# The last RMSNorm of a two-layer decoder trunk: TensorE adds the last tile's squares, the root's table is loaded ahead, two output tiles are scaled by halves

**Profiler page.** The page is one execution under the profiler, slowest core; times in us unless marked ns, Lnnn a source line. Parts: engine busy times, 40 slices in busy tenths (PEclk is TensorE's granted clock), DMA queues, the critical chain, the costliest instruction groups (busy, mean ns, idle before and its releaser), DMA issues.

```text
span 1937.7 us, 40813 instructions
## 1 busy us (share of the span) xinstructions
PE 1897.4 (98%) x15500; PEld 1870.2 (97%) x15500; DVE 1345.1 (69%) x2498; ACT 1099.2 (57%) x2228; POOL 1093.4 (56%) x811
## 2 busy tenths in 40 slices
PE   5999999999999999999999999999999999999997
PEld 5999999998999999999999999999998999999997
DVE  7976677576574986678578756874865568857774
ACT  4664566635445665566656646664353466645662
POOL 3666566732225666566766656676323366665763
PEclk9999999999999999999999999999999999999998
DMA  4233233331212232322323332324212222233331
GB/s 140 83 104 107 86 104 100 103 116 66 102 55 102 84 106 94 106 94 96 101 83 104 103 99 94 104 96 135 77 56 93 88 88 94 90 112 99 99 107 60
DMA packets 92114, 185.65 MB, mean 96 GB/s; under 512 B 12880, under 2 KB 22768, under 8 KB 91376
## 3 DMA queue, kind: packets, MB, share of 16 engines
q1 hardware_dynamic: 84096, 170.04, 26.7%
q10 hardware_dynamic: 7824, 13.00, 1.9%
HBM read 178.09 MB, written 6.95 MB: 95 GB/s over the span
## 4 chain that ended last, share of the span: by engine, by line
PE 93%; DVE 5%; ACT 1%; issue 1%; DMA 0%; POOLq 0%; POOL 0%; DVEq 0%; ACTq 0%
PE ps L822 57%; PE ps L782 22%; PE ps L831 7%; PE ps L1054 1%; PE ps L1043 1%; PE ps L810 1%; PE ps L1026 1%; DVE h_end L1711 1%; PE ps L1167 0%; DVE h_end L1714 0%; PE ps L802 0%; PE ps L1065 0%; DVE g_buf L2298 0%; DMA x<-xT 0%; DVE x L2360 0%
## 5 line engine op out<-in xcount | busy, mean ns | idle before, releaser
L822 PE MATMUL ps<-rhs,w_hi 128*128 128x272 f32 x4256 | 805.0, 289 | 0.0
L822 PEld LDWEIGHTS ps<-rhs,w_hi 128*128 128x128 f32 x4256 | 669.6, 188 | 0.6 <-DVE ssum L1901 0.5
L822 PE MATMUL ps<-rhs,w_lo 128*128 128x272 f32 x2128 | 614.1, 289 | 0.0
L659 POOL TENSOR_TENSOR w_lo<-w_raw,w_hi 128x512 fp32r<-128x512 f32 x272 | 350.9, 1295 | 248.4 <-ACT w_hi L1323 248.3
L822 PEld LDWEIGHTS ps<-rhs,w_lo 128*128 128x128 f32 x2128 | 402.3, 189 | 0.0
L653 POOL TENSOR_TENSOR w_lo<-w_raw,w_hi 128x1024 fp32r<-128x1024 f32 x80 | 190.9, 2388 | 347.8 <-ACT w_hi L1267 332.7
L822 PE MATMUL ps<-act_c,w_hi 128*128 128x272 f32 x1792 | 354.4, 289 | 1.1 <-DVE h_mid L1752 0.7
L659 POOL TENSOR_TENSOR w_lo<-s_tmp,w_hi 128x512 fp32r<-128x512 f32 x216 | 282.6, 1320 | 32.5 <-ACT w_hi L1323 32.3
L822 PEld LDWEIGHTS ps<-act_c,w_hi 128*128 128x128 f32 x1792 | 287.7, 188 | 1.8 <-DVE h_mid L1752 1.2
L782 PE MATMUL ps<-h_mid,w_hi 128*128 128x272 f32 x1600 | 276.6, 291 | 0.0
L822 PE MATMUL ps<-act_c,w_lo 128*128 128x272 f32 x896 | 258.3, 288 | 0.0
(11 more groups left out here) (291 smaller groups left out, 3161.0 us busy)
## 6 DMA issues: line engine op xcount, KB each, us to landing
w_raw<-stream SPq DMA_DIRECT2D x380, 256.0 KB, 2.9
w_raw<-stream SPq DMA_DIRECT2D x80, 512.0 KB, 3.3
g_buf<-stream SPq DMA_DIRECT2D x52, 256.0 KB, 2.8
pl_raw<-stream SPq DMA_DIRECT2D x64, 192.0 KB, 2.9
x<-xT ACTq DMA_DIRECT2D x8, 272.0 KB, 6.0
y_d<-x SPq DMA_DIRECT2D x8, 272.0 KB, 2.1
s<-s_d ACTq DMA_DIRECT2D x2, 1024.0 KB, 4.9
s_s_d<-s ACTq DMA_DIRECT2D x2, 1024.0 KB, 4.6
```

Of the source, the lines that this page charges most:

```text
L659: pool.tensor_tensor(operand(w_lo, j, half), source(op, s, half), operand(w_hi, j, half).bitcast(F32), ALU.subtract).then_inc(pool_low, 1)
L822: ins = pe.matmul(bank(s, at), w[:, k * P:(k + 1) * P], moving[:, k, side, r, :], start=fresh and k == 0 and w is hi and side == 0, stop=k ...
```

**Starting point.**

| what | value |
|---|---|
| time, median of 3 runs | 1942.62 us (1941.68 to 1943.07) |
| profiled execution: its own time / its span | 1939.54 us / 1937.7 us |
| TensorE busy (matmul) | 1897.4 us, 98% |
| VectorE, ScalarE, GpSimd busy | 69%, 57%, 56% |
| chain that ended last, by engine | PE 93%, DVE 5%, ACT 1%, issue 1% |
| granted TensorE clock, mean | 0.997 |
| stores of the output | 8 x 272.0 KB, 2.1 us from issue to landing |

**Computes.**

```python
def rmsnorm(x, g):
    xf = x.astype(jnp.float32)
    y = xf * lax.rsqrt(jnp.mean(xf * xf, axis=-1, keepdims=True) + EPS)
    return (y * g.astype(jnp.float32)).astype(x.dtype)
...
    x = x + 0.5 * swiglu(rmsnorm(x, n2), ffn2_gu, ffn2_down)
    ...
    y_prompt = rmsnorm(xp, norm_final)
    y_sample = rmsnorm(xs, norm_final)
```

**Modification.** After the last layer `norm_sum` and `norm_spread` are replaced by `final_sum` and `final_spread`. `final_sum` sums `ssum` without the last tile's squares, then accumulates the squares of the last tile into the same columns of bank 6, half 0 and half 1, each when ScalarE has made it; GpSimd no longer adds that tile. `final_spread` spreads half 0 first and signals, then half 1. ScalarE executes one Sqrt on a column of `ost` before the squares of the last tile. VectorE scales half 0 of tiles 0 and 1 behind the first signal, half 1 of both behind the second, and then the other six tiles whole.

```diff
--- before.py
+++ after.py
@@ -769,7 +769,7 @@
                 if l + 1 < DEPTH:
                     low(l + 1, 2)
                     low(l + 1, 3)
-                add_square(l, 2, KT - 1)
+                    add_square(l, 2, KT - 1)
 
         @block.tensor
         def _(pe):
@@ -801,6 +801,32 @@
                 for c, (at, w) in enumerate(PIECES):
                     ins = pe.matmul(ps[0:w, 6, c:c + 1], ssum[:, at:at + w], ones[:, 0:1], start=True, stop=True)
                 ins.then_inc(norm_summed, 1)
+
+            def final_sum():
+
+                squares = d_sq[1][:, (KT - 1) % 2, :]
+                pe.wait_ge(sq_added, DEPTH * 3 * (KT - 2))
+                for c, (at, w) in enumerate(PIECES):
+                    pe.matmul(ps[0:w, 6, c:c + 1], ssum[:, at:at + w], ones[:, 0:1], start=c == 0, stop=False,
+                              skip_group_check=True)
+                for hf in range(2):
+                    pe.wait_ge(part_sq, part_count(DEPTH - 1, 1, KT - 1, hf))
+                    for c, (at, w) in enumerate(PIECES):
+                        if at // TH == hf:
+                            ins = pe.matmul(ps[0:w, 6, c:c + 1], squares[:, at:at + w], ones[:, 0:1], start=False,
+                                            stop=True, skip_group_check=True)
+                ins.then_inc(norm_summed, 1)
+
+            def final_spread():
+
+                pe.wait_ge(rs_ready, DEPTH * 3 + 1)
+                for hf in range(2):
+                    for c, (at, w) in enumerate(PIECES):
+                        if at // TH == hf:
+                            o = at % TH
+                            ins = pe.matmul(ps[:, 6 + hf, o:o + w], nrt[0:w, c:c + 1].to_broadcast([w, P]),
+                                            ident[0:w, 0:w], start=True, stop=True)
+                    ins.then_inc(rs_spread, 1)
 
             def norm_spread(phase):
 
@@ -1251,8 +1277,8 @@
                 ffn_half(l, 0)
                 mixer(l)
                 ffn_half(l, 1)
-            norm_sum(DEPTH * 3)
-            norm_spread(DEPTH * 3)
+            final_sum()
+            final_spread()
 
 
         @block.scalar
@@ -1493,6 +1519,8 @@
                 unit_high(l, half, 0, "S3")
                 for s in range(NU):
                     window(l, half, s)
+                if is_final(l, half):
+                    act.activation(ost[:, 0:1], eps[:, :], ACT.Sqrt)
                 out_part(l, half, NU - 1, 2)
                 out_part(l, half, NU - 1, 3)
 
@@ -2354,11 +2382,22 @@
                 ffn_half(l, 1)
 
             scale_ready(DEPTH * 3)
+            def final_part(n, hf=None):
+
+                g = LG + 2 * KT + n
+                part, rows = (halves(x[:, n, :]), pair(3)) if hf is None else \
+                    (x[:, n, hf * TH:(hf + 1) * TH], ps[:, 6 + hf, 0:TH])
+                return dve.scalar_tensor_tensor(out=part, in0=part, scalar=lp[:, g:g + 1], in1=rows,
+                                                op0=ALU.mult, op1=ALU.mult)
+
             dve.wait_ge(rs_spread, DEPTH * 3 + 1)
-            for n in range(KT):
-                g = LG + 2 * KT + n
-                dve.scalar_tensor_tensor(out=halves(x[:, n, :]), in0=halves(x[:, n, :]), scalar=lp[:, g:g + 1],
-                                         in1=pair(3), op0=ALU.mult, op1=ALU.mult).then_inc(y_ready, 1)
+            final_part(0, 0)
+            final_part(1, 0)
+            dve.wait_ge(rs_spread, DEPTH * 3 + 2)
+            final_part(0, 1).then_inc(y_ready, 1)
+            final_part(1, 1).then_inc(y_ready, 1)
+            for n in range(2, KT):
+                final_part(n).then_inc(y_ready, 1)
 
 
 def constants():
```

**Outcome.** Run time stayed within half a per cent, down by 0.13%.

| | before | after |
|---|---|---|
| time, median of 21 runs | 1941.68 us (1940.91 to 1943.2) | 1939.07 us (1937.01 to 1940.63) |
| profiled execution: its own time / its span | 1939.54 / 1937.7 us | 1938.92 / 1937.1 us |
| start of the last square, in the trace | 1922.60 | 1924.40 |
| start of the spread behind it | 3.86 us | 2.04 us |
| first store issued behind it | 7.75 us | 5.37 us |

The ratio is 0.9987, with a 95% interval of 0.9981 to 0.9993: 2.6 us or 0.13% faster (the interval is 1.4 to 3.7 us). That is clear of the noise, and the medians lie inside 0.2%.

A forecast was written before the change was run, and what follows sets the result against it. TensorE bounds the kernel, but a chain of small steps behind its last product sets the end. Tiles ending at 1931.4 against 1935.16, less 0.2 us for stores, save 3.6 us: 1939.0 us, range 1937.8 to 1941.0.

The forecast's parts named there:

- GpSimd's addition off the chain: Behind the last product: GpSimd's 1.36 us leaves the chain, and TensorE's sum ends at about 1924.0 instead of 1925.72.
- The table load: Root's table on ScalarE: its 1.28 us load moves into idle time, and the last tile's squares shouldn't undo it.
- The spread at full clock: Last norm's spread: starts at 1924.7 before the clock fell, half 0 ready at 1925.5 and half 1 at 1926.1.
- a rival with the spread at 3.03 us and a gain of 2.3 us: Clock already falls at the spread, which takes 3.03 us again; gain about 2.3 us, no chance given.
- The halves: VectorE's scaling behind the spread: four half pieces at 0.43 us end at 1927.2, six tiles at 0.70 at 1931.4.
- 0.2 us for stores that come closer together: Final stores of 272 KB: same distance behind the tiles, perhaps 0.2 us worse because the first two come closer together.

**Why the forecast time held and the forecast saving didn't.**

The main cause of the gain is that GpSimd's addition of the last tile's squares left the chain: TensorE adds them itself, and together with the table load ahead the spread starts 1.82 us earlier behind the start of the last square. "Tail" below is the time from that start to the end of the span: 15.10 us before, 12.70 after.

The forecast was 1939.0 us, and 1939.07 was measured, 0.13% faster and within 0.2% as forecast. But the saving in it was 3.6 us and the measured one is 2.6. The time fits by luck: the kernel before, taken again with 21 runs, has a median of 1941.68 us and not the 1942.62 of three runs from which the forecast subtracted. Two differences of about 1 us cancelled. The run times alone would still allow 3.6 us (the interval is 1.4 to 3.7, and the median of the kernel before was 1942.49 and 1942.07 us in two later series). The traces don't: the tail got only 2.40 us shorter.

**GpSimd's addition off the chain: right, and the main cause.** The forecast said that the spread would start 1.8 us earlier because TensorE adds the last squares itself, with the older sum done behind the last product. The spread starts 2.04 us behind the start of the last square, and started 3.86 before: 1.82 us saved, three quarters of the 2.40 us by which the tail got shorter. 1.42 us of it come with the new sum alone, and 0.40 with the table loaded ahead. With only the new sum made, the kernel takes 1940.07 us against 1942.49, and its tail is 1.65 us shorter than before. With only the sum put back to GpSimd, and the table and the halves kept, it takes 1942.27, the ratio to before is 1.0001 (0.9991 to 1.001), and the tail is no shorter than before (15.68 us). So without this part nothing is gained.

**The table load: right, and needed by the sum.** The forecast said that squares wouldn't undo the early load, read from 5 loads in 7 norms, and the new trace has 4 + 1. It said only that the load moves into idle time. What it is worth showed in the run without it: 0.40 us. Before, the load ended at 1923.04 + 1.28 = 1924.32, 1.4 us ahead of the end of the sum (1925.72) for which the root waited, and cost nothing. With the new sum, which ends 1.31 us behind the start of the last square, a load behind that square (0.44 + 1.28 = 1.72 us) is the last to end. The Trainium skill, page "ScalarE: Activation LUTs", section "What ACT_TABLE_LOAD costs", puts the load at about 1283 ns, and the trace agrees (1283). It adds a drain of 1380 ns for each switch, which these traces don't show on the chain: where the table isn't loaded ahead, the root starts 0.01 us behind the end of the load, and the load 0.02 us behind the square.

**The spread at full clock: this step failed.** The forecast read that the clock fell shortly before the old spread (1926.46), and concluded that a spread at 1924.7 would escape it and be over in 1.4 us. It took 2.76 us: 0.9 us at 1.00 and the rest at 0.50. Its size at full clock was nearly right (the spread of an earlier norm took 1.59 us at 1.00); its time for the fall was wrong. The error was to hold the fall fixed on the trace's time axis, where it lies anywhere from 1925.8 to 1929.6 in the eight traces. Counted from the end of the last product it varies less: 4.2 us before, 3.9 after, and 3.7 (new sum alone), 3.3 (sum put back), 4.8 (no table ahead), 3.3 (five extra matmuls), 4.3 (no halves) and 3.6 us (fifteen extra matmuls). Each comes from the granted clock of the stretch in which it fell: a clock of 0.66 over the 2.76 us of the spread is (0.66 - 0.50) x 2 x 2.76 = 0.9 us at 1.00, and so the fall at 1927.3, against a last product that ended at 1923.4. With the change the spread starts 1926.44 - 1923.40 = 3.0 us behind the last product, so a fall at 3.3 to 4.8 us comes 0.3 to 1.8 us into it. The forecast had the first whole tile ready for its store 2.1 us behind the start of the spread (half 0 after 0.8, then three half pieces at 0.43), and the store was issued 1929.77 - 1926.44 = 3.3 us behind it. That is the 1.2 us which the tail's saving (2.40 us) lacks of the forecast 3.6. The forecast did name a rival with the spread at 3.03 us and a gain of 2.3 us, and the trace of the kernel after (2.40 us) lies next to that one.

The Trainium skill, page "TensorE: Matmul & The Clock Gate", section "Part 1: The HAM clock gate", says of the clock's rise at the start of a kernel that its moment varies from run to run, since the monitor's window is free-running. If the same holds for the fall, it can't be placed from one trace. The eight traces (3.3 to 4.8 us) fit that, but they are of eight kernels, one execution each, so they don't show it for one kernel.

More work on TensorE didn't keep the clock up. With five extra matmuls of 272 columns behind the sum the clock fell 3.3 us behind the last product, and with fifteen between and behind the sums, where TensorE was busy in every stretch from the last product to the spread, 3.6 us behind it. Whether still denser work would hold it wasn't tried.

**The halves: forecast as part of the gain, and worth nothing.** The forecast let VectorE start on half 0 at 1925.5, while half 1 is still being spread. In the trace VectorE starts 1.11 us into the spread, but the spread in two parts is longer: 3.44 us against 3.03 with the whole of it at half clock, 3.26 against 2.79 with the clock falling 0.3 us in, 2.43 against 2.00 with the fall at 1.3. One visible part is a second gap of 0.22 us in the weight loads, where 128-row pieces give way to 16-row ones; the order by halves makes that change twice. The other half of the story is the stores. From the first store's issue to the end of the span all eight traces have 7.3 to 7.4 us, with whole tiles and with halves. The DMA engines are 0.98 busy from 1930.30 to 1935.90, at 379 GB/s, so a second store that comes sooner only waits longer, and only the first one's issue counts. Halves bring it from 0.86 us behind the end of the spread (1930.35 - 1929.49) to 0.57 (1929.77 - 1929.20), and the longer spread takes that back. At nearly equal clock the halves lose 0.14, 0.17 and 0.12 us from the start of the spread to the end, in one pair of traces each. With the halves undone alone the kernel has a ratio of 0.9984 (0.9974 to 0.9993) to before, against 0.9987 (0.9981 to 0.9993) with them. The forecast's 0.2 us for stores that come closer together shows in the landing, which goes from 2.1 to 2.4 us, but not in the stretch from the first issue to the end.

The tail's 2.40 us are then: 1.82 us by the sum with the table ahead of it, about 0.7 us because the clock fell 0.9 us into the spread and not before it (the spread in two parts took 3.44 us at half clock and 2.76 here), and about 0.1 us lost by the halves. The term of the clock differs from one execution to another: with halves the spread took 3.26 us with the fall 0.3 us in, and 2.43 with the fall at 1.3. It is there because the spread now starts 3.0 us behind the last product, ahead of the fall at 3.3 to 4.8; before, it started 4.9 us behind it.

**What to carry to other kernels.**

When another engine's last addition stands between the last result and a reduction on TensorE, let TensorE accumulate the last operand itself and sum the rest ahead of it. Then look again at what was hidden behind the step that went: here a table load of 1.28 us would have given back 0.40 us of the 1.8. Price small matmuls behind the last dense product by several traces, as the clock can fall early or late in them, and split a stage into halves only if the split itself doesn't lengthen it.

**What the runs showed of the hardware.**

- The granted clock fell 3.3 to 4.8 us behind the end of the last dense product in all eight traces, also where TensorE stayed busy without a gap, with 20 one-column instructions and ten 272-column ones in between (fall at 3.6 us).
- Seven of the eight traces also have one or two stretches at 0.50 far ahead of the tail, as the kernel after has (0.83 over 534 to 544 us, which is 3.4 us at 0.50). With none the last square starts at 1922.60, with 3.4 us in all at 1924.12 to 1924.40, with 6.8 us at 1925.58 to 1925.92. A difference of 2 us between two single executions can come from these alone.
- Spread and sum at either clock: twelve instructions of the spread took 3.03 us at 0.50 throughout, 2.00 us with 1.25 us of it at 1.00, and 1.59 us at 1.00 throughout. The twelve of the sum took 1.24 us at 1.00, and 1.67 us with the clock falling within them.
- Switching the weight loads from 128 rows to 16 leaves a gap of 0.22 to 0.23 us at half clock, and none that the traces show where the change came at 1.00; in two parts instead of one the spread took 0.41 to 0.47 us longer.
- Eight stores of 272 KB from one queue set the end at a pace of their own: 7.3 to 7.4 us from the first issue to the end of the span, whether VectorE finished the first two tiles 0.46 or 0.70 us apart. The DMA engines were 0.98 busy meanwhile, at 379 GB/s.
